# The routing table moved from GpSimd to VectorE, with filler matmuls ahead of the rank matmul

**Trace summary.** The page is one execution under the profiler, slowest core; times in us unless marked ns, Lnnn a source line. Parts: engine busy times, 40 slices in busy tenths (PEclk is TensorE's granted clock), DMA queues, the critical chain, the costliest instruction groups (busy, mean ns, idle before and its releaser), DMA issues.

```text
span 1504.2 us, 20810 instructions
## 1 busy us (share of the span) xinstructions
PE 1377.2 (92%) x6907; PEld 1138.0 (76%) x6907; DVE 912.4 (61%) x1197; ACT 731.1 (49%) x1125; POOL 196.9 (13%) x264
## 2 busy tenths in 40 slices
PE   6899888999999989998889999999999999999960
PEld 2766467999999879986557788888888878877850
DVE  1325557633333386225875797555557999999967
ACT  1323545233333343323444684445446888888851
POOL 1000002500000032004320725000000000000013
PEclk9899989999999999999999899999999999999985
DMA  9885553884444415446655799766667999999922
GB/s 337 264 273 199 195 185 106 298 267 125 127 126 127 131 51 143 111 165 225 240 168 169 252 387 334 244 191 228 187 190 242 374 382 379 378 381 374 378 77 90
DMA packets 255249, 342.21 MB, mean 228 GB/s; under 512 B 16927, under 2 KB 210749, under 8 KB 255053
## 3 DMA queue, kind: packets, MB, share of 16 engines
q1 hardware_dynamic: 241210, 299.55, 60.4%
q0 software_dynamic: 12688, 41.72, 7.4%
q10 hardware_dynamic: 1282, 0.04, 0.0%
HBM read 318.65 MB, written 21.55 MB: 226 GB/s over the span
## 4 chain that ended last, share of the span: by engine, by line
PE 79%; DVE 11%; ACT 4%; issue 3%; DMA 3%; SPq 1%; POOL 0%; DVEq 0%; ACTq 0%; POOLq 0%
PE PS L2061 25%; PE PS L478 15%; PE PS L2068 12%; PE PS L467 6%; PE PS L468 6%; PE PS L469 6%; DVE wlo L453 2%; PE PS L597 2%; PE PS L2036 1%; DMA raw<-in_ada_w 1%; ACT BIG L1493 1%; DVE X L772 1%; DVE BIG L767 1%; DVE stats L774 1%; PE PS L622 1%
## 5 line engine op out<-in xcount | busy, mean ns | idle before, releaser
L453 DVE TENSOR_TENSOR wlo<-raw,whi 128x1024 fp32r<-128x1024 f32 x130 | 172.2, 1351 | 230.4 <-ACT whi L450 230.0
L1926 DVE TENSOR_TENSOR wlo<-BIG,whi 128x1024 fp32r<-128x1024 f32 x192 | 239.2, 1260 | 70.7 <-ACT whi L1922 69.2
L1922 ACT ACTIVATE whi<-BIG 128x1024 fp32r<-128x1024 f32 x192 | 202.7, 1060 | 68.3 <-PE PS L2061 42.0
L2061 PE MATMUL PS<-whi,Hh 128*128 128x512 f32 x560 | 224.0, 400 | 2.3 <-DVE Hl L1983 2.2
L2061 PE MATMUL PS<-whi,Hl 128*128 128x512 f32 x560 | 219.6, 392 | 0.0
L2061 PE MATMUL PS<-wlo,Hh 128*128 128x512 f32 x560 | 219.6, 392 | 0.0
L467 PE MATMUL PS<-Hh,whi 128*128 128x384 f32 x608 | 206.8, 340 | 10.1 <-DVE Hl L757 6.5
L1926 DVE TENSOR_TENSOR wlo<-raw,whi 128x1024 fp32r<-128x1024 f32 x150 | 184.2, 1239 | 48.6 <-ACT whi L1922 47.0
L468 PE MATMUL PS<-Hl,whi 128*128 128x384 f32 x608 | 205.3, 338 | 0.0
L469 PE MATMUL PS<-Hh,wlo 128*128 128x384 f32 x608 | 205.1, 337 | 0.0
L1922 ACT ACTIVATE whi<-raw 128x1024 fp32r<-128x1024 f32 x150 | 158.5, 1059 | 58.7 <-PE PS L2068 32.3
(11 more groups left out here) (354 smaller groups left out, 1949.0 us busy)
## 6 DMA issues: line engine op xcount, KB each, us to landing
raw<-in_moe_w_gu SPq DMA_DIRECT2D x224, 256.0 KB, 5.9
BIG<-in_moe_w_gu SPq DMA_DIRECT2D x224, 256.0 KB, 6.0
raw<-in_ada_w SPq DMA_DIRECT2D x96, 512.0 KB, 4.5
BIG<-in_moe_w_down SPq DMA_DIRECT2D x80, 512.0 KB, 7.3
raw<-in_ffn_w_gu SPq DMA_DIRECT2D x44, 512.0 KB, 3.9
raw<-in_w_in_c SPq DMA_DIRECT2D x32, 512.0 KB, 3.9
raw<-in_moe_w_down SPq DMA_DIRECT2D x32, 512.0 KB, 7.2
scr_tok<-BIG POOLq DMA_DIRECT2D x29, 512.0 KB, 9.3
```

The lines of the kernel that those rows point to most:

```text
L453: self.eng.tensor_tensor(wlo[:, s, :], raw[:, s, :], whi[:, s, :].bitcast(f32), ALU.subtract).then_inc(lo_made, 1)
L1922: act.activation(whi[:, slot(v), :], moe_raw(v), ACT.Copy).then_inc(hi_made, 1)
L1926: dve.tensor_tensor(wlo[:, slot(v), :], moe_raw(v), whi[:, slot(v), :].bitcast(f32), ALU.subtract).then_inc(lo_made, 1)
L2061: last = pe.matmul(PS[:, 6 * b + c % 2, :], lhs, wt[:, s, 512 * k:512 * k + 512], start=(q == 0 and k == 0 and lhs is h and wt is whi), st ...
```

**Old kernel.**

| | before |
|---|---|
| median of 3 runs | 1509.84 us |
| the profiled execution | 1505.81 us |
| its span in the trace | 1504.2 us |
| PE busy | 1377.2 us, 92% |
| VectorE (DVE) busy | 912.4 us, 61% |
| ScalarE (ACT) busy | 731.1 us, 49% |
| GpSimd (POOL) busy | 196.9 us, 13% |
| a weight split on VectorE, BIG source | 1.26 us mean |
| rank matmul starts, token matmuls start, first expert matmul | 830.86, 832.81, 841.80 us |
| VectorE's first operation of the masks starts | 831.78 us |
| GpSimd's table, first and last operation start | 832.86, 862.5 us |

**Computes.**

```python
def _moe_swiglu(h, router_w, router_b, w_gu, w_down):
    logits = jnp.einsum('btd,de->bte', h, router_w, preferred_element_type=jnp.float32)
    logits = logits + router_b.astype(jnp.float32)
    top_val, top_idx = lax.top_k(logits, TOP_K)
    top_w = jax.nn.softmax(top_val, axis=-1)
    combine = jnp.sum(jax.nn.one_hot(top_idx, N_EXPERTS, dtype=jnp.float32) * top_w[..., None], axis=-2)
    out = jnp.zeros(h.shape, jnp.float32)
    for e in range(N_EXPERTS):
        out = out + combine[..., e:e + 1] * _swiglu(h, w_gu[e], w_down[e]).astype(jnp.float32)
    return out.astype(h.dtype)
```

**Patch.** The table is computed by VectorE instead of GpSimd, with fewer operations (scans and reductions instead of log steps), at the end of its routing part and so ahead of its pass 0. The three operations that make the weights of the two experts (wts) move from the end of VectorE's routing part to a place ahead of its wait for the rank matmul, with their wait for ScalarE's exponential (gap_exp). PE runs eight filler matmuls of 384 columns, whose result nobody reads, ahead of the rank matmul. On GpSimd the part of the norm that scales X (pool_norm 2), and the load after it, move from behind the store of pass 0's result to ahead of it.

```diff
--- before.py
+++ after.py
@@ -1722,6 +1722,8 @@
                 last.then_inc(hn_turned, 1)
 
         def pe_route(pe):
+            pe.wait_ge(hn_copied, 2)
+            keep_clock(pe, 8)
             pe.wait_ge(route_step, 3)
             pe.matmul(PS[:, 1, 0:4 * NE], C("small", 128, 1, 1).to_broadcast([128, 128]), acum.rearrange("p t e -> p (t e)"), start=True, stop=False,
                       skip_group_check=True)
@@ -1772,6 +1774,11 @@
             ch.step(dve.tensor_tensor(acum[:, 2, :], asum[:, 0, :], asum[:, 1, :], ALU.add))
             dve.tensor_tensor(acum[:, 3, :], acum[:, 2, :], asum[:, 2, :], ALU.add).then_inc(route_step, 1)
 
+            dve.wait_ge(gap_exp, 1)
+            ch.step(dve.tensor_scalar(wts[:, :, 1:2], e2[:, :, 1:2], 1.0, None, ALU.add))
+            ch.step(dve.reciprocal(wts[:, :, 0:1], wts[:, :, 1:2]))
+            ch.step(dve.tensor_tensor(wts[:, :, 1:2], wts[:, :, 0:1], e2[:, :, 1:2], ALU.mult))
+
             dve.wait_ge(route_step, 4)
             rank = PS[:, 1, 0:3 * NE].rearrange("p (t e) -> p t e", t=TT)
             ch.step(dve.scalar_tensor_tensor(slf, asum[:, :, 0:1].to_broadcast([128, TT, 2]), FAR,
@@ -1779,84 +1786,56 @@
             for t in range(TT):
                 last = dve.tensor_scalar(sel[:, t, :], C("iota_far"), slf[:, t, 0:1], None, ALU.is_equal)
             last.then_inc(sel_made, 1)
-            dve.tensor_copy(rkc, PS[:, 1, 0:4 * NE].rearrange("p (t e) -> p t e", t=4)).then_inc(sel_made, 1)
+            ch.step(dve.tensor_copy(rkc, PS[:, 1, 0:4 * NE].rearrange("p (t e) -> p t e", t=4)))
             for v in range(RING - OUT_LAST, RING):
                 dve_unit_lo(dve, v)
             dve_tokens(dve, 0, 0, False)
-            dve.wait_ge(gap_exp, 1)
-            ch.step(dve.tensor_scalar(wts[:, :, 1:2], e2[:, :, 1:2], 1.0, None, ALU.add))
-            ch.step(dve.reciprocal(wts[:, :, 0:1], wts[:, :, 1:2]))
-            dve.tensor_tensor(wts[:, :, 1:2], wts[:, :, 0:1], e2[:, :, 1:2], ALU.mult)
-
-        def pool_table(pool, ch):
-
-            def prefix(dst, x):
-
-                tmp = bb[:, 9, :]
-                pool.tensor_copy(dst[:, 0:1], x[:, 0:1])
-                ch.step(pool.tensor_tensor(dst[:, 1:NE], x[:, 1:NE], x[:, 0:NE - 1], ALU.add))
-                pool.tensor_copy(tmp[:, 0:2], dst[:, 0:2])
-                ch.step(pool.tensor_tensor(tmp[:, 2:NE], dst[:, 2:NE], dst[:, 0:NE - 2], ALU.add))
-                pool.tensor_copy(dst[:, 0:4], tmp[:, 0:4])
-                ch.step(pool.tensor_tensor(dst[:, 4:NE], tmp[:, 4:NE], tmp[:, 0:NE - 4], ALU.add))
-
-            bc3 = lambda x: x.unsqueeze(1).to_broadcast([128, TT, NE])
-            pool.wait_ge(sel_made, 2)
             over, over2, dbl, sgl, cd, cs, cap, near, far = (bb[:, i, :] for i in range(9))
             count, rank = rkc[:, 3, :], rkc[:, 0:3, :]
-            pool.tensor_scalar(over, count, 128.0, None, ALU.is_gt)
-            ch.step(pool.tensor_scalar(over2, count, 256.0, None, ALU.is_gt))
-            pool.tensor_copy(dbl[:, 1:NE], over[:, 1:NE])
-            ch.step(pool.memset(dbl[:, 0:1], 0.0))
-            prefix(cd, dbl)
-            ch.step(pool.tensor_scalar(cd[:, 7:8], cd[:, 6:7], 0.0, None, ALU.is_equal))
-            ch.step(pool.tensor_tensor(dbl[:, 7:8], cd[:, 7:8], over[:, 7:8], ALU.add))
-            ch.step(pool.tensor_scalar(dbl[:, 7:8], dbl[:, 7:8], 0.0, None, ALU.is_gt))
-            ch.step(pool.tensor_tensor(cd[:, 7:8], cd[:, 6:7], dbl[:, 7:8], ALU.add))
-            ch.step(pool.tensor_tensor(sgl, over2, dbl, ALU.subtract))
-            ch.step(pool.tensor_scalar(sgl[:, 1:NE], sgl[:, 1:NE], 1.0, None, ALU.add))
-            ch.step(pool.tensor_tensor(sgl[:, 0:1], over[:, 0:1], over2[:, 0:1], ALU.add))
-            prefix(cs, sgl)
-            ch.step(pool.tensor_scalar(near, cd, 256.0, -128.0, ALU.mult, ALU.add))
-            ch.step(pool.memset(near[:, 0:1], 0.0))
-            ch.step(pool.tensor_scalar(cap, dbl, 256.0, None, ALU.mult))
-            ch.step(pool.memset(cap[:, 0:1], 128.0))
-            ch.step(pool.tensor_tensor(far, cs, sgl, ALU.subtract))
-            ch.step(pool.tensor_scalar(far, far, 128.0, 128.0, ALU.mult, ALU.add))
-            ch.step(pool.tensor_scalar(over, cd, 256.0, None, ALU.mult))
-            ch.step(pool.tensor_tensor(far, far, over[:, 7:8].to_broadcast([128, NE]), ALU.add))
-            ch.step(pool.tensor_tensor(far, far, cap, ALU.subtract))
-            ch.step(pool.tensor_tensor(far, far, near, ALU.subtract))
-            ch.step(pool.tensor_tensor(rk, rank, bc3(cap), ALU.subtract))
-            ch.step(pool.tensor_scalar(rk, rk, 0.0, None, ALU.is_ge))
-            ch.step(pool.tensor_tensor(rk, rk, bc3(far), ALU.mult))
-            ch.step(pool.tensor_tensor(rk, rk, bc3(near), ALU.add))
-            ch.step(pool.tensor_tensor(rk, rk, rank, ALU.add))
+            dve.tensor_scalar(over, count, 128.0, None, ALU.is_gt)
+            ch.step(dve.tensor_scalar(over2, count, 256.0, None, ALU.is_gt))
+            dve.tensor_copy(dbl[:, 1:NE], over[:, 1:NE])
+            ch.step(dve.memset(dbl[:, 0:1], 0.0))
+            ch.step(dve.tensor_reduce(cd[:, 6:7], dbl[:, 0:NE - 1], AX.X, ALU.add))
+            ch.step(dve.scalar_tensor_tensor(dbl[:, 7:8], cd[:, 6:7], 0.0, over[:, 7:8], ALU.is_equal, ALU.max))
+            ch.step(dve.tensor_tensor_scan(cd, one.to_broadcast([128, NE]), dbl, 0.0, ALU.mult, ALU.add))
+            ch.step(dve.tensor_tensor(sgl, over2, dbl, ALU.subtract))
+            ch.step(dve.tensor_scalar(sgl[:, 1:NE], sgl[:, 1:NE], 1.0, None, ALU.add))
+            ch.step(dve.tensor_tensor(sgl[:, 0:1], over[:, 0:1], over2[:, 0:1], ALU.add))
+            ch.step(dve.tensor_tensor_scan(cs, one.to_broadcast([128, NE]), sgl, 0.0, ALU.mult, ALU.add))
+            ch.step(dve.tensor_scalar(near, cd, 256.0, -128.0, ALU.mult, ALU.add))
+            ch.step(dve.memset(near[:, 0:1], 0.0))
+            ch.step(dve.tensor_scalar(cap, dbl, 256.0, None, ALU.mult))
+            ch.step(dve.memset(cap[:, 0:1], 128.0))
+            ch.step(dve.tensor_tensor(far, cs, sgl, ALU.subtract))
+            ch.step(dve.tensor_scalar(far, far, 128.0, 128.0, ALU.mult, ALU.add))
+            ch.step(dve.scalar_tensor_tensor(far, cd[:, 7:8].to_broadcast([128, NE]), 256.0, far, ALU.mult, ALU.add))
+            ch.step(dve.tensor_tensor(far, far, cap, ALU.subtract))
+            ch.step(dve.tensor_tensor(far, far, near, ALU.subtract))
+            ch.step(dve.tensor_tensor(rk, rank, bc3(cap), ALU.is_ge))
+            ch.step(dve.tensor_tensor(rk, rk, bc3(far), ALU.mult))
+            ch.step(dve.tensor_tensor(rk, rk, bc3(near), ALU.add))
+            ch.step(dve.tensor_tensor(rk, rk, rank, ALU.add))
             for kk in range(2):
-                last = pool.tensor_tensor(wk[:, kk], oh[:, kk], rk, ALU.mult)
+                last = dve.tensor_tensor(wk[:, kk], oh[:, kk], rk, ALU.mult)
             ch.step(last)
-            w6 = wk.rearrange("p k t e -> p (k t) e")
-            for m in (4, 2, 1):
-                ch.step(pool.tensor_tensor(w6[:, :, 0:m], w6[:, :, 0:m], w6[:, :, m:2 * m], ALU.add))
             for kk in range(2):
-                pool.tensor_copy(slot_u[:, :, kk:kk + 1], wk[:, kk, :, 0:1])
+                last = dve.tensor_reduce(slf[:, :, kk:kk + 1], wk[:, kk], AX.X, ALU.add)
+            ch.step(last)
+            dve.tensor_copy(slot_u[:, :, :], slf)
 
             k16 = C("iota16", 1).unsqueeze(2).to_broadcast([1, 16, NE])
-            pool.tensor_copy(ctl_f[0:1, 0:1], cd[0:1, 7:8])
-            ch.step(pool.tensor_tensor(ctl_f[0:1, 1:2], cd[0:1, 7:8], cs[0:1, 7:8], ALU.add))
-            ch.step(pool.tensor_scalar(cs[0:1, :], cs[0:1, :], cd[0:1, 7:8], None, ALU.add))
-            pool.tensor_tensor(eid[:, :, 0:NE], k16, cd[0:1, :].unsqueeze(1).to_broadcast([1, 16, NE]), ALU.subtract)
-            ch.step(pool.tensor_tensor(eid[:, :, NE:2 * NE], k16, cs[0:1, :].unsqueeze(1).to_broadcast([1, 16, NE]),
-                                       ALU.subtract))
-            ch.step(pool.tensor_scalar(eid, eid, 0.0, None, ALU.is_ge))
-            ch.step(pool.tensor_tensor(eid[:, :, 8:16], eid[:, :, 8:16], eid[:, :, 0:8], ALU.add))
-            ch.step(pool.tensor_tensor(eid[:, :, 8:12], eid[:, :, 8:12], eid[:, :, 12:16], ALU.add))
-            ch.step(pool.tensor_tensor(eid[:, :, 8:10], eid[:, :, 8:10], eid[:, :, 10:12], ALU.add))
-            ch.step(pool.tensor_scalar(eid[:, :, 6:7], eid[:, :, 7:8], -float(NE), None, ALU.mult))
-            ch.step(pool.tensor_tensor(eid[:, :, 8:9], eid[:, :, 8:9], eid[:, :, 9:10], ALU.add))
-            ch.step(pool.tensor_tensor(eid[:, :, 8:9], eid[:, :, 8:9], eid[:, :, 6:7], ALU.add))
-            ch.step(pool.tensor_scalar(ctl_f[0:1, 2:18].unsqueeze(2), eid[:, :, 8:9], float(NE - 1), None, ALU.min))
-            pool.tensor_copy(ctl[:, :], ctl_f[:, :]).then_inc(route_step, 1)
+            dve.tensor_copy(ctl_f[0:1, 0:1], cd[0:1, 7:8])
```

(15 more changed lines are left out.)

**Outcome.** The kernel now needs 1.1% more time.

| | before | after |
|---|---|---|
| median | 1509.86 us (1505.81 to 1512.01) | 1526.59 us (1523.7 to 1528.62) |
| ratio, 95% interval | | 1.0112 [1.0086, 1.014] |
| the profiled execution and its span | 1505.81 and 1504.2 us | 1527.22 and 1525.6 us |
| PE busy | 1377.2 us | 1385.1 us |
| last turn of tokens starts, PE L693 | 820.45 us | 820.86 us |

The kernel became 1.1% slower. The last two lines of the table bound the search: ahead of the last turn of the tokens the traces differ by 0.4 us, behind the start of pass 1 by 0.3 us. All else, 20.7 us in these two traces, arose in the 100 us between. The difference of the medians is 16.7 us: the profiled execution of before was its fastest, so differences between traces come out some 4 us larger than those of medians.

The account below looks back on a forecast made before the run. The prediction took the chain PE, VectorE, PE into expert pass 0 as the bound. Token matmuls +4.5 and a stall of 2 gave +6.5, plus 0.2 for the clock: 1516.5 us (+0.44%), range 1511.5 to 1520.5.

Parts of the forecast that it names:

- a term put at nothing: GpSimd beside the chain: PE waits for nothing from its table, shortening it gives nothing back; the norm's move got no term.
- the wait for the exponential: Before VectorE's masks: ScalarE's exponential comes after four weight copies, so token matmuls start near 837.3 instead of 832.81, +4.5 us.
- +0.2 for the clock: Token matmuls and new stall: fillers save at most 1.1 us, PE's idle time and another half-speed stretch offset it; net +0.2.
- the table on VectorE: Ahead of pass 0: 38 small VectorE operations at about 0.2 us, 7.7 us in all.
- a wait of PE of 2 us: In pass 0: VectorE makes the first product at +12.0 us from the first expert matmul, PE asks at +9.9.
- the fillers cost nothing: Ahead of the token matmuls: eight filler matmuls, about 0.32 us each at half clock, end before those start, so cost nothing.

**Why the prediction was wrong.**

**The main cause of the loss is GpSimd's norm, and the prediction gave it no term.** Moved ahead of the store of pass 0's result, its six 128x1024 operations ran from 878 to 897.3 us, inside pass 0. There a weight split on VectorE took 2.7 to 3.4 us instead of 1.23, and PE, which before had not waited there, stood idle for 0.93 and 8.55 us and then ran 12 matmuls at the low clock (5.49 us instead of 2.80). With the norm alone put back the kernel took 1516.5 us, against 1526.6 with the whole change: 10.1 of the 16.7 us. With the norm alone moved in the kernel before, it took 1514.8 against 1510.1 us: a smaller loss by the medians, in a trace in which the norm started later, near the end of pass 0, and the stretch up to pass 1 was 8.6 us longer.

The step that failed is a term put at nothing without a reason. The prediction asked of GpSimd's work only whether PE waits for what comes from it, said that it doesn't, which was so in the trace, and then added up VectorE's and PE's terms alone; the norm's move is part of the change and stands nowhere in the sum. An engine off the chain can still slow one that is on it. The Trainium skill, page "SBUF — State Buffer", section "Who interferes with whom", says that a VectorE instruction with two inputs in SBUF contends with a GpSimd instruction that reads SBUF, that the lock is exclusive, and that with at most one such input, outside the 2-port modes, it does not contend. The traces agree: the splits, with both inputs in SBUF, went from 1.23 to 2.7 us or more and kept step with GpSimd's operations, while VectorE's operations with one input in PSUM stayed at 0.41 us. No run here changed a split's inputs to show the port itself.

**The loss could have been read from the kernel before.** There the norm ran from 916 to 936 us, and the splits beside it took 2.5 to 3.4 us. VectorE's timeline of the kernel before, and the window around it (us, busy us and instructions of PE, PEld, DVE, ACT, POOL, granted clock, DMA share, GB/s):

```profile
920.77 2.57 DVE L1926 TENSOR_TENSOR wlo<-BIG,whi 128x1024 fp32r<-128x1024 f32 x1 [0.79 <-ACT whi L1922]
...
924.26 5.78 DVE L1926 TENSOR_TENSOR wlo<-BIG,whi 128x1024 fp32r<-128x1024 f32 x2 [0.26 <-ACT whi L1922]
```

```profile
916.00:936.00 20.00, 20.00 (x92) 16.43 (x91) 17.66 (x13) 9.08 (x13) 19.40 (x7) 1.00 0.95 316
```

PE lost nothing by it (busy 20.00 of the 20 us), because in pass 1 it works on two blocks per weight unit: it needs a unit every 2.8 us, where in pass 0, with one block, it needs one every 1.4 us. The same overlap is covered in one place and costs 10 us in the other.

**Pace.** In pass 0 VectorE needs 1.23 us of every 1.4 for the splits alone. At 3 us a split it delivers less than half of what PE takes, and six operations of 3.2 us mean some 19 us at that rate. Even one third of the norm in pass 0 (two of its six operations, the rest of the change kept) made PE wait 0.78 and 1.71 us in the trace, though the time (1517.4 us against 1516.5 with the whole norm late) doesn't tell the two apart.

**What held: the wait for the exponential.** It was forecast that VectorE would make the masks only after ScalarE's exponential, behind four weight copies, and the token matmuls would start 4.5 us late. They did, 4.45 us when counted from the last turn of the tokens. On top of it they took 8.1 us instead of 7.0, since the clock fell while PE was idle for 3.81 us behind the fillers (0.61 on the mean of 835 to 840 us); the prediction had allowed +0.2 for the clock. In the kernel with the norm put back, moving the three operations on the expert weights, and with them the wait for the exponential, back behind VectorE's share of the tokens made the time go from 1516.5 to 1508.9 us, 7.6 us (4.1 of it ahead of the first expert matmul in the traces). So this is the second cause, and by the medians the rest of the loss.

**What held: the table on VectorE.** Forecast were 38 operations in 7.7 us and a wait of PE of 2 us; measured were 7.1 us and 2.31 us. The wait came about in another way than forecast. PE asked for the first product at +8.47 us from the first expert matmul, since that stretch ran at the full clock, and got it at +10.78, where the kernel before had asked at +9.9 after a stretch partly at half the clock (0.66 in 842 to 847 us): +0.9 up to there. The low clock came behind the wait instead (0.63 granted in 859 to 863 us), and 12 matmuls took 4.16 us, in the kernel before 2.75. With the norm put back pass 0 is 2.6 us longer than before, all in all, near the forecast +2. With the table alone moved, it is 1.65 us longer in the trace, but the kernel took 1508.4 against 1510.1 us, a ratio of 0.9997 [0.9982, 1.0011]: no difference shown, and up to 1.7 us not excluded.

**What held: the fillers cost nothing as changed.** They ended at 833.5 us, while VectorE waited until 836.0. But they bought nothing either, for the clock fell in the wait behind them. With only 1.06 us of idle time behind them, and the table alone moved besides, the kernel took 1508.9 us, without them 1508.4, not told apart. The token matmuls took 5.60 us there against 6.97, yet a trace without fillers (the kernel before with only the norm moved) has 5.60 too, so a gain by them is not shown. The prediction had put the most that they could save at 1.1 us, from a window that ended at 835 us; the clock of the kernel before stayed at 0.50 until about 835.7.

**The sum.** The prediction's 1516.5 us is the time of the kernel with the norm put back, 1516.52 us. That the two agree to the decimal is partly luck: in the traces the part that it had looked at cost 8.2 us (5.6 up to the first expert matmul, 2.6 in pass 0) against a forecast 6.7, the clock's share of +0.2 being the term that was too small. The range missed because one part of the diff, two lines on GpSimd, had been left out of the sum.

**What to carry to other kernels.**

Cost every moved piece by what it runs beside in its new place, not only by whether the chain passes through its engine: look up, in the trace of before, how long the neighbours' operations took while it ran. The same overlap can be free in a stage where the shared engine has half its time to spare and cost 10 us in one where it has a tenth. And before moving a wait to the front of an engine's order, read where its releaser stands in the other engine's order: here a 0.19 us exponential stood behind 3.9 us of copies.

**What the runs showed of the hardware.**

- A VectorE tensor_tensor of 128x1024 f32 with both inputs in SBUF takes 1.23 us alone and 2.5 to 3.9 us beside GpSimd's tensor_tensor of the same size; GpSimd's own takes 2.4 to 3.4 us there. VectorE's busy time in the windows doesn't tell the two apart: 10.00 of 10 us with 4 operations, 9.30 with 10.
- After PE had been idle for 3.81 us, 48 matmuls of 128 columns took 8.11 us. After 1.06 us they took 5.60 us in one trace with eight fillers ahead, and without fillers 6.95 to 6.99 us in three traces and 5.60 in a fourth. In both traces with 5.60 the clock had fallen ahead of the last turn of the tokens and was back before these matmuls; the fillers' part in it is open.
- GpSimd's table of 59 small operations ended 30.7 us after the start of the token matmuls in two executions and 35.8 us in a third; the same table in 38 operations on VectorE took 7.1 us.
